# Attention projections and half of the output projection in plain float32, with another order of units and splits

**Trace summary.** One profiled execution on the slowest core, in us unless ns is written; L12 is line 12 of the kernel. 1 busy time (PEld: TensorE's weight loads), 2 busy tenths in 40 slices (PEclk: granted clock), 3 DMA queues, 4 the chain that ended last, 5 costly groups with the idle time before them and its releaser, 6 DMA issues.

```text
span 392.2 us, 5475 instructions; the slowest of 8 cores (385.0 to 392.2 us)
## 1 busy us (share of the span) xinstructions
PE 351.8 (90%) x2130; PEld 249.7 (64%) x2130; DVE 277.0 (71%) x351; ACT 188.4 (48%) x208; POOL 19.3 (5%) x31
## 2 busy tenths in 40 slices
PE   0879999999999999989969799987699999999972
PEld 0558799788868878878645599844344455455540
DVE  3773999466189246888889625577775999999973
ACT  3770343452060226444994644354345767557732
POOL 0031053000000010000000000200000000000000
PEclk9998699999999699999999989998989999999987
DMA  8970049763352699789997943399999999999000
GB/s 208 332 256 11 1 145 184 216 184 107 109 166 49 157 301 337 279 243 305 317 332 267 293 174 111 121 272 297 358 339 338 330 337 341 333 338 340 14 0 27
DMA packets 13305, 86.95 MB, mean 222 GB/s; under 512 B 1768, under 2 KB 1896, under 8 KB 3680
## 3 DMA queue, kind: packets, MB, share of 16 engines
q1 hardware_dynamic: 12080, 83.56, 65.8%
q0 software_dynamic: 1056, 2.95, 3.5%
q10 hardware_dynamic: 144, 0.10, 0.1%
HBM read 86.31 MB, written 0.28 MB: 221 GB/s over the span
## 4 chain that ended last, share of the span: by engine, by line
PE 69%; DVE 15%; ACT 7%; DMA 5%; issue 2%; SPq 1%; DVEq 0%; ACTq 0%
PE ps L1014 15%; PE ps L1015 15%; PE ps L1016 15%; PE ps L1156 9%; DVE w_lo L710 7%; PE ps L1112 4%; DMA x_raw<-in_xT 3%; ACT w_hi L547 3%; PE ps L1121 2%; DMA raw<-in_stream 2%; PE ps L1180 1%; PE ps L1182 1%; PE ps L1231 1%; ACT S L603 1%; PE ps L1190 1%
## 5 line engine op out<-in xcount | busy, mean ns | idle before, releaser
L710 DVE TENSOR_TENSOR w_lo<-raw,w_hi 128x2048 fp32r<-128x2048 f32 (+1 forms) x60 | 136.5, 2275 | 25.1 <-ACT w_hi L547 23.2
L547 ACT ACTIVATE w_hi<-raw 128x2048 fp32r<-128x2048 f32 x59 | 113.0, 1915 | 32.3 <-PE ps L1016 21.0
L1014 PE MATMUL ps<-xw_hi,w_hi 128*128 128x512 f32 (+1 forms) x128 | 51.2, 400 | 12.8 <-DVE w_lo L722 11.1
L1014 PE MATMUL ps<-w_hi,act_hi 128*66 128x512 f32 x132 | 55.4, 420 | 5.5 <-DVE w_lo L710 3.0
L1015 PE MATMUL ps<-w_lo,act_hi 128*66 128x512 f32 x132 | 53.3, 404 | 0.0
L1016 PE MATMUL ps<-w_hi,act_lo 128*66 128x512 f32 x132 | 53.0, 401 | 0.0
L1015 PE MATMUL ps<-xw_lo,w_hi 128*128 128x512 f32 (+1 forms) x128 | 49.9, 390 | 0.0
L1016 PE MATMUL ps<-xw_hi,w_lo 128*128 128x512 f32 (+1 forms) x128 | 49.5, 386 | 0.0
L1156 PE MATMUL ps<-raw,h_whole 128*66 128x512 f32 x88 | 39.6, 592 | 0.0
L1014 PEld LDWEIGHTS ps<-xw_hi,w_hi 128*128 128x128 f32 x128 | 26.4, 206 | 19.7 <-issue 11.8
L1014 PEld LDWEIGHTS ps<-w_hi,act_hi 128*66 128x66 f32 x132 | 18.4, 140 | 18.7 <-DVE w_lo L710 6.3
(11 more groups left out here) (196 smaller groups left out, 455.4 us busy)
## 6 DMA issues: line engine op xcount, KB each, us to landing
raw<-in_stream SPq DMA_DIRECT2D x74, 1024.0 KB, 9.8
x_raw<-in_xT SPq DMA_DIRECT2D x4, 512.0 KB, 10.9
x_tok<-in_xt SPq DMA_DIRECT2D x1, 2048.0 KB, 16.7
raw<-in_stream SPq DMA_DIRECT2D x2, 512.0 KB, 9.2
table<-lines_scratch POOLq DMA_DIRECT2D x8, 128.0 KB, 7.0
table<-lines_scratch POOLq DMA_DIRECT2D x4, 194.0 KB, 4.6
con<-in_consts SPq DMA_DIRECT2D x1, 338.5 KB, 15.6
w_post<-in_post POOLq DMA_DIRECT2D x1, 264.0 KB, 11.4
```

Of the source, the lines that this page charges most:

```text
L547: tell(act.activation(w_hi[HI[n]][:, :], raw[SLOT[n]][:, :], ACT.Copy), hi_done)
L710: tell(dve.tensor_tensor(w_lo[SLOT[n]][:, cols], raw[SLOT[n]][:, cols], w_hi[HI[n]][:, cols].bitcast(F32), ALU.subtract), lo_done)
L1014: pe.matmul(dst, w[0], m[0], start=first and i == 0, stop=False)
```

**Starting point.**

| What | Before |
|---|---|
| time, median of 2 runs | 396.54 us (395.70 to 397.38) |
| the profiled execution's own time, and its span | 394.08 us, 392.2 us |
| busy: TensorE, VectorE, ScalarE | 351.8, 277.0, 188.4 us |
| weight splits: high parts on ScalarE | 59 x 1915 ns = 113.0 us |
| weight splits: low parts on VectorE | 60 x 2275 ns = 136.5 us |
| chain that ended last: TensorE, VectorE, ScalarE, DMA | 69%, 15%, 7%, 5% |

**Task.**

```python
proj = rms_norm(x, pre_mix_norm) @ w_in
y_attn = attention_branch(attn_cols, rel_bias)      # (512, 512)
y_hgrn = hgrn2_branch(hg_cols, lb, hgrn_norm)       # (512, 512)
merged = sigmoid(gate0) * (y_attn @ w_branch_attn) + sigmoid(gate1) * (y_hgrn @ w_branch_hgrn)
x = x + rms_norm(merged @ w_out, post_mix_norm)     # w_out: 1024 x 1024
h = rms_norm(x, pre_ffn_norm)
x = x + rms_norm(conv_ffn(h, w_up, conv_w, conv_b, w_down), post_ffn_norm)
```

**Patch.** BA and the WO units with i % 2 == 1 are no longer split, but multiplied as plain float32; the second merged half is kept whole (late_whole). The order of the projections is BH 0, BA 0, BH 1, BA 1. The transposes of the first merged half follow BH 1, not BA 1. A table (SPLIT_WITH) says with which unit each split is made.

```diff
--- before.py
+++ after.py
...
@@ -61,7 +62,7 @@
 VALUES = ("V1", "V2")
 UNITS = [(n, i) for n in ("F", "I", "HQ", "K1", "Q1", "K2", "Q2", "K0", "Q0", "V0", "OG") for i in range(2)]
 UNITS += [("G", i) for i in range(8)] + [(n, i) for n in VALUES for i in range(2)]
-UNITS += [("BH", i) for i in range(2)] + [("BA", i) for i in range(2)]
+UNITS += [(n, i) for i in range(2) for n in ("BH", "BA")]
 UNITS += [("WO", i) for i in (0, 2, 1, 3)]
 DOWN_LAG = 4
 for _u in range(PAIRS + DOWN_LAG):
...
@@ -144,13 +145,13 @@
 N_SLOTS = BASE_SLOTS + len(EXTRA_SLOTS)
 
 BASE_HI = 3
-HI_AFTER_PAST, HI_AFTER_PV = 22, 39
+HI_AFTER_PAST, HI_AFTER_PV = 22, 44
 EXTRA_HI = {HI_AFTER_PAST: 3, HI_AFTER_PAST + 1: 4, HI_AFTER_PV: 5}
 
 
 def whole_weights(n):
 
-    return UNITS[n][0] in VALUES or UNITS[n][0] == "U" and UNITS[n][1] % 2 == 1
+    return UNITS[n][0] in VALUES + ("BA",) or UNITS[n][0] in ("WO", "U") and UNITS[n][1] % 2 == 1
 
 
 def split_count(n):
...
@@ -180,26 +181,21 @@
 HI, HI_BEFORE, _ = slot_plan(BASE_HI, EXTRA_HI, whole_weights)
 
 
+SPLIT_WITH = {AT["G", 6]: AT["BH", 0], AT["G", 7]: AT["BH", 1], AT["V1", 0]: AT["BH", 1], AT["V1", 1]: AT["WO", 0],
+              AT["V2", 0]: AT["WO", 0], AT["V2", 1]: AT["WO", 2], AT["BH", 0]: AT["WO", 2], AT["BA", 0]: AT["U", 0],
+              AT["BH", 1]: AT["U", 2], AT["BA", 1]: AT["U", 2], AT["WO", 0]: AT["U", 2], AT["WO", 2]: AT["U", 2],
+              AT["WO", 1]: AT["U", 2]}
+
+
 def split_ahead(n):
 
-    if n in (AT["WO", 2], AT["WO", 1]):
-        return AT["U", 1]
+    if n in SPLIT_WITH:
+        return SPLIT_WITH[n]
     if n >= AT["U", 2 * PAIRS - 2] and n < AT["D", PAIRS - 1 - DOWN_LAG]:
         return AT["D", PAIRS - 2]
     if n >= AT["WO", 3]:
         return min(N_UNITS - 1, n + 5)
-    if n < HI_AFTER_PAST - 2:
-        ahead = 2
-    elif n <= AT["G", 5]:
-        ahead = 3
-    elif n <= AT["V1", 0]:
-        ahead = 2
-    elif n == AT["V1", 1]:
-        ahead = 3
-    elif n == AT["BH", 0]:
-        ahead = 5
-    else:
-        ahead = 4
+    ahead = 2 if n < HI_AFTER_PAST - 2 else 3
     return [m for m in range(n + 1, N_UNITS) if not whole_weights(m)][ahead - 1]
 
 
...
@@ -213,9 +209,9 @@
 TRANSPOSE_AFTER = {AT["OG", 1] + pair: pair for pair in range(HEADS // 2)}
 LATE_BANKS = ((4, 5), (3, 7))
 VALUE_STEPS = [(name, i, k) for name in VALUES for i in range(2) for k in range(4)]
-MERGED_AFTER = {AT["BA", 1]: 0, AT["WO", 0]: 1}
+MERGED_AFTER = {AT["BH", 1]: 0, AT["WO", 0]: 1}
 UP_AFTER = {(AT["U", 2 * u + 2] if u < PAIRS - 1 else AT["D", PAIRS - 1 - DOWN_LAG]): u for u in range(PAIRS)}
-CLOSE = AT["BH", 1]
+CLOSE = AT["BH", 0]
 GELU_AFTER = {n + 1: u for n, u in UP_AFTER.items()}
 DOWN_AFTER = {n + 2: u for n, u in UP_AFTER.items()}
 
...
@@ -643,13 +638,11 @@
                 if n == YH_SPLIT:
                     act.wait_ge(yh_ready, 1)
                     tell(act.activation(yh_hi[:, :, :], yh[:, :, :], ACT.Copy), yh_hi_done)
-                if n == AT["V2", 1]:
-                    act.wait_ge(ya_ready, HH)
-                    tell(act.activation(ya_hi[:, :, :], ya[:, :, :], ACT.Copy), ya_hi_done)
                 if n in MERGED_AFTER:
                     half = MERGED_AFTER[n]
                     act.wait_ge(mt_done, half + 1)
-                    tell(act.activation(act_hi[:, 4 * half:4 * half + 4, :], per_query(4 + half, 4), ACT.Copy, scale=0.5), m_hi)
+                    dst = late_whole[:, :, :] if half else act_hi[:, 0:4, :]
+                    tell(act.activation(dst, per_query(4 + half, 4), ACT.Copy, scale=0.5), m_hi)
                 if name == "WO" and i % 2:
                     act.wait_ge(unit_done, done(n))
                     tell(act.activation(junk[:, 0:512], fill, ACT.Square, accum_out=ss[:, i // 2:i // 2 + 1]), wo_sq)
...
@@ -915,8 +908,6 @@
                         ins = dve.tensor_copy(ya[:, cc, :].rearrange("p (j r) -> p r j", r=RES),
                                               ps[:, 6, cc * RES * QJ:(cc + 1) * RES * QJ].rearrange("p (r j) -> p r j", r=RES)[:, :, ::-1])
                         tell(ins, ya_ready)
-                    dve.wait_ge(ya_hi_done, 1)
-                    tell(dve.tensor_tensor(ya_lo[:, :, :], ya[:, :, :], ya_hi[:, :, :].bitcast(F32), ALU.subtract), ya_split)
                 if name == "BH":
 
                     dve.wait_ge(unit_done, done(n))
...
@@ -924,11 +915,9 @@
                     dve.wait_ge(fill_read["act"], read(FILLS.index((AT["G", 5 + 2 * i], 0))))
                     tell(dve.scalar_tensor_tensor(m_h[:, cols], gate[:, DM + 512 * i:DM + 512 * i + 512], 1.0, fill, ALU.add, ALU.mult),
                          fill_read["dve"])
-                if n in MERGED_AFTER:
-                    half = MERGED_AFTER[n]
-                    ks = slice(4 * half, 4 * half + 4)
-                    dve.wait_ge(m_hi, half + 1)
-                    tell(dve.scalar_tensor_tensor(act_lo[:, ks, :], per_query(4 + half, 4), 0.5, act_hi[:, ks, :].bitcast(F32),
+                if n == AT["BH", 1]:
+                    dve.wait_ge(m_hi, 1)
+                    tell(dve.scalar_tensor_tensor(act_lo[:, 0:4, :], per_query(4, 4), 0.5, act_hi[:, 0:4, :].bitcast(F32),
                                                   ALU.mult, ALU.subtract), m_split)
                 if name == "BA":
                     dve.wait_ge(unit_done, done(n))
...
@@ -990,7 +979,7 @@
                     dve.wait_ge(a_hi, u + 1)
                     tell(dve.tensor_tensor(a_hl[u % DOWN_LAG][:, :, OWN:], a_raw[u % 2][:, :, :], a_hl[u % DOWN_LAG][:, :, 0:OWN].bitcast(F32),
                                            ALU.subtract), a_split)
-                if n >= AT["G", 0] and n + 1 not in UP_AFTER and n != AT["BH", 0]:
+                if n >= AT["G", 0] and n + 1 not in UP_AFTER:
                     low_until(split_ahead(n))
             dve.wait_ge(half_done, 2)
             tell(dve.tensor_copy(both[:, 512:], ps[:, 7, :]), both_ready[1])
...
@@ -1144,19 +1133,20 @@
                 if name == "BH":
                     pe.wait_ge(yh_split, 1)
                     hi, lo = yh_hi, yh_lo
-                elif name == "BA":
-                    pe.wait_ge(ya_split, 1)
-                    hi, lo, cols = ya_hi, ya_lo, slice(RES - HALO, RES * QJ)
-                elif name == "WO":
-                    pe.wait_ge(m_split, half + 1)
-                elif name == "U" and half:
-
-                    pe.wait_ge(h2_hi, 2)
+                elif whole_weights(n):
+                    if name == "BA":
+                        pe.wait_ge(ya_ready, HH)
+                        src, cols = ya, slice(RES - HALO, QR)
+                    else:
+                        pe.wait_ge(h2_hi if name == "U" else m_hi, 2)
+                        src = late_whole
                     for k in range(4):
-                        ins = pe.matmul(ps[0:QN, bank_of(*FILLS[q]), :], h2_whole[:, k, :], raw[SLOT[n]][:, 512 * k:512 * k + 512],
-                                        start=False, stop=k == 3)
+                        ins = pe.matmul(ps[0:QN, bank_of(*FILLS[q]), :], src[:, k, cols], raw[SLOT[n]][:, 512 * k:512 * k + 512],
+                                        start=name == "BA" and k == 0, stop=k == 3)
                     ins.then_inc(unit_done, 1)
                     return
+                elif name == "WO":
+                    pe.wait_ge(m_split, 1)
                 elif name == "U":
                     pe.wait_ge(h2_split, 1)
                 else:
...
@@ -1350,7 +1340,8 @@
                 if n == AT["WO", 3]:
                     for half in range(2):
                         pe.wait_ge(h2_ready, half + 1)
-                        pe.wait_ge(m_split, 2)
+                        pe.wait_ge(m_split, 1)
+                        pe.wait_ge(m_hi, 2)
                         turn(per_query(4 + half, 4), h2[:, 512 * half:512 * half + 512], 4).then_inc(h2t_done, 1)
                 if n in UP_AFTER:
                     u = UP_AFTER[n]
...
```

More of the change, by code:

```diff
@@ L48 @@
 QJ = 17
-QT0 = SEQ - RES * QJ
+QR = RES * QJ
+QT0 = SEQ - QR
 NEAR = P + QN
@@ L334, in build @@
         act_lo = place("act_lo", [P, KC, QN], F32R)
-        h2_whole = place("h2_whole", [P, 4, QN])
+        late_whole = place("late_whole", [P, 4, QN])
         sl, th = place("sl", [QN, 512]), place("th", [QN, 512])
@@ L350, in build @@
         ya = place("ya", [P, HH, RES * QJ])
-        ya_hi, ya_lo = [place(n, [P, HH, RES * QJ], F32R) for n in ("ya_hi", "ya_lo")]
         mx = place("mx", [P, 4, HEADS])
@@ L415, in build @@
             sem("q_zero"), sem("scores_done"), sem("scores_read"), sem("low_ready"), sem("exp_done"), sem("p_ready"))
-        near_turned, far_turned, pt_near, pt_far, ya_ready, ya_hi_done, ya_split = (
-            sem("near_turned"), sem("far_turned"), sem("pt_near"), sem("pt_far"), sem("ya_ready"), sem("ya_hi_done"), sem("ya_split"))
+        near_turned, far_turned, pt_near, pt_far, ya_ready = (
```

(5 more changed lines are left out.)

**Estimate beforehand.** The prediction took TensorE there as bounded by VectorE and ScalarE; fewer splits and more passes alone gave about -2 us, but waiting for U 2 put the output units' end at +7: 396.5 + 7 = 403.5 us, range 393.5 to 407.5.

**Effect.** Slower: a run takes 3.0% more time than it did.

The changed kernel takes 408.99 us (median of 11 runs), the kernel before 397.27 us (10 runs beside it). The ratio is 1.0297, 95% interval 1.0262 to 1.0331: slower by about 11.7 us. Executions in which a die ran slower at a lower granted clock (441.51 us here, and one each in two of the experiments) are in the medians but not in the ratios, and a ratio can differ by up to 0.4% from the quotient of the medians beside it. The profiled execution took 407.51 us, its span is 405.7 us.

The account below looks back on a forecast made before the run.

Parts of the forecast that it names:

- the main wait: Second merged half: TensorE, done with WO 0 near 268, waits for the merge behind the U 2 split, until about 278.1.
- the load start about 255 and take 16.7 us: Load of U 2, issued when a buffer came free: lands about 271.9, and its split precedes the merge of BA 1.
- full clock for the three output units after it: WO 2, 1 and 3: 2.8 + 2 x 3.43 = 9.6 us, ending near 287.7 where before they ended at 280.6.
- the gap of 4.7 us ahead of the first output unit: Between last projection and first output unit (263.1 to 267.8): the first merged half is now split while the last projection runs.
- four plain units for four split ones: On TensorE: 3.43 us per plain float32 unit against 2.8 per split unit, 4 x 0.67 = 2.7 us more.
- should move as a whole: Up and down stage behind the output units: TensorE's, so it shifts by the same 7 us, 396.5 + 7 = 403.5 us.
- the rival: Follow-ups' main rival: the time goes to plain float32 passes (4 x 0.67 us) and TensorE's clock with them; no chance given.

**Why the prediction was right in direction and too small.**

The measured time is 408.99 us beside 397.27 for the kernel before, a ratio of 1.0297. The forecast was 403.5 us, slower by 7 us, with a range up to 407.5. The direction and the main wait held. What failed is the extent of the sum: it began at BH 0, left all the time ahead of that as it was, and moved everything behind the output units as a whole. The stage ahead grew by 3.1 us and the stages behind by 2.5 us.

**Main cause.** The changed kernel splits the up unit U 2 in the step of BH 1, ahead of the merge of BA 1 on VectorE. The load of U 2 took 13.1 us to land, the merge stood behind the split, and TensorE waited 6.33 us for the merged half. With that split alone made later, in the step of the last output unit, the ratio fell from 1.0297 to 1.0029: 10.6 us. The forecast named this wait and worked it out from the load.

**Its size came out near by luck.** The forecast had the load start about 255 and take 16.7 us, as in the trace before, a wait of TensorE of some 10 us (268 to 278.1), and full clock for the three output units after it (9.6 us). On the slowest core the load started at 259.71 and took 13.1 us, so it landed at 272.8, within 1 us of the forecast's 271.9, by two errors that nearly cancel. The wait was 6.33 us, and the units took longer: the first of them ran at a granted clock of 0.50, behind TensorE's idle time, and took 5.16 us, not 2.8. By medians of the cores the stretch from BH 0 to the first transposes of h2 grew from 31.9 to 37.2 us, by 5.3 where 7 was forecast. With the split of U 2 late it took 28.3 us, so the wait and the clock behind it cost 8.9 us and the rest of the change saves 3.6.

**The gain was there, and larger than forecast.** The forecast said that the gap of 4.7 us ahead of the first output unit goes and that four plain units for four split ones cost 0.67 us each, 2.7 in all: 2 us less. The gap does go, and a plain unit takes 3.44 us in both kernels against 2.77 for a split one. What the forecast left out is the clock behind the old gap: in the kernel before the first output unit took 4.35 us, most of it at a granted clock of 0.50, and in the changed kernel it runs at full clock. That is 1.6 us more, which makes the 3.6. The Trainium skill (FP8 and Floating Point Precision, TensorE Precision Notes) says that true FP32 takes four passes through the array. By that count a plain unit against three float32r passes would be 4:3; the trace has 3.44 to 2.77, or 1.24, and the measurement decides.

**First missing term: the value stage.** The value stage runs from the first weighing of tokens to BH 0; the forecast put its change at nothing. But the new order of units is also the order of the loads. BH 1 moved one unit back in the stream, and its split stayed in the step of G 7, the last gate unit, so ScalarE waited longer for the load, with the last gate and the first value step behind it. TensorE's wait at that step grew from 1.98 to 5.04 us on one core, and the value stage from 32.2 to 35.3 us by the median. Loading BH 1 ahead of BA 0 again, each into the other's buffer and with nothing else changed, took the stage to 30.6 us and the ratio to 1.0237. Splitting BH 1 two steps later took the stage to 28.3 us and the ratio to 1.0123.

**Second missing term: "should move as a whole".** The up and down stage did, 74.8 us in both. The stretch from the h2 transposes to the first up transposes grew by 0.8 us and the tail, from the last up transposes to the end, by 1.7 us. Both are the clock. On the slowest cores the first up unit took 5.16 us in the changed kernel, all of it at a granted clock of 0.50, and 4.35 us before, where the clock rose within it. The last eight down matmuls start 0.43 us apart in the changed kernel (granted clock 0.50) and 0.23 us apart before (0.97). The tail stayed at 23.0 us with the splits of U 2 and BH 1 both late, and four of eight cores had about 23 in the kernel before with the split of BH 1 late, so it does not hang on the two waits; what sets the clock there was not isolated.

The stages differ by 3.1 + 1.5 + 3.8 + 0.8 + 1.7 = 10.9 us by medians, less 1.8 ahead of the value stage, where the cores of one run differ by more than that (213.8 to 221.3 us in the changed kernel). The slowest core sets the time, so the 11.7 us are not split more finely than that.

**What the rival got.** That the plain float32 passes themselves cost the 11.7 us is ruled out: with the splits of U 2 and BH 1 made later, and all the plain units kept, the kernel took 389.81 us beside 395.04 for the kernel before.

**What to carry to other kernels.**

When a list sets both the order of work and the order of loads, a swap in it moves landings too: go through every early split of a moved unit, also those ahead of the stretch that the change is meant for. Put a split that waits for a load behind the work of its engine that is ready, unless its weights are needed first. Price such a wait with the slow clock behind it: here 6.3 us of waiting cost another 2.6 in the stage behind it.

**What the runs showed of the hardware.**

ScalarE and VectorE ran nothing past an instruction that waited. In the changed kernel VectorE stood 6.71 us ahead of the split of U 2 at 274.85, while the input of the merge behind it was ready near 269, when BA 1 ended and WO 0 began. ScalarE (core 0) stood 4.00 us ahead of the high part of BH 1 at 219.63, with the last gate behind it at 221.57, though the matmuls of that gate ended near 217.7; with the split of BH 1 late the gate ran at 218.63. The Trainium skill (TensorE: Matmul & The Clock Gate, Architectural detail) calls the queues of these two engines strict FIFO, which means first in, first out; the trace agrees.

TensorE ran at the lower clock behind idle time in both kernels: granted 0.50 behind the gap of 4.7 us in the kernel before and behind the wait of 6.33 us in the changed one, and 1.00 in the same units where no wait stood ahead of them.

A load of 1 MB took 13.1 us (changed kernel) and 16.7 us (kernel before) to land when two other loads and the broadcasts of the norms were on their way, and 5.1 us when it was issued between 244 and 246 us in the kernel before, with no other load issued until 251.9. No run varied this alone.
